# A decoder block on 8 cores: another order of x and weight transfers in the head, and squares added on GpSimd

## The diff under test

GpSimd asks for the second weight piece when x's first piece (phase 0, quarter 0) is in, and for the third and fourth together when quarter 1 of phase 1 is in. SyncE's queue waits for the third and the fourth piece before the first two transfers of x's phase 2, and for the seventh piece (the semaphore of slot 6) before the transfer of the convolution taps. GpSimd's program takes over the 12 additions of squares from VectorE, between its weight requests; the fifth piece follows quarter 0 of phase 3, the sixth and seventh quarter 2, and three more stand behind the last addition. Only blocks 0 and 1 are still interleaved by phases; block 2 does its four in a row. ScalarE's and VectorE's programs are reordered to match, and the masks of blocks 0 and 1 (`umask`), which the transfers of `u` wait for, are done within block 2.

```diff
-    order = [(0, 0), (0, 1), (1, 0), (1, 1), (0, 2), (1, 2), (2, 0), (2, 1), (2, 2), (0, 3), (1, 3), (2, 3)]
-    order += [(j, h) for j in range(3, NJ) for h in range(NP)]
+    order = [(0, 0), (0, 1), (1, 0), (1, 1), (0, 2), (1, 2), (0, 3), (1, 3)]
+    order += [(j, h) for j in range(2, NJ) for h in range(NP)]
 ...
 # TensorE
-        for h in range(2):
-            gg(0, h)
-            xsum(h)
-            gv(0, h)
+        gg(0, 0)
+        xsum(0)
+        gv(0, 0)
+        gg(0, 1)
+        gv(0, 1)
         gg(1, 0)
+        xsum(1)
         gg(1, 1)
         gv(1, 0)
         gv(1, 1)
         gg(0, 2)
-        xsum(2)
         gv(0, 2)
         gg(1, 2)
+        xsum(2)
         gv(1, 2)
-        for h in range(3):
-            gg(2, h)
+        gg(0, 3)
+        gv(0, 3)
         xsum(3)
-        for h in range(3):
-            gv(2, h)
-        for j in range(3):
-            gg(j, 3)
-            gv(j, 3)
+        gg(1, 3)
+        gv(1, 3)
 ...
 # GpSimd
-        e.wait_ge(d_x[0][2], 16)
+        def xadd(h, q):
+
+            n = 3 * h + q - 1
+            e.wait_ge(x_sq, 4 * h + q + 1)
+            if n:
+                e.wait_ge(x_add, n)
+            e.tensor_tensor(out=xacc[h % 2], in0=xacc[h % 2], in1=xsq[n % 2], op=ALU.add).then_inc(x_add, 1)
+
+
+        e.wait_ge(d_x[0][0], 16)
         load()
-        for h in (1, 2):
-            e.wait_ge(d_x[h][2], 16)
-            load()
-            e.wait_ge(d_w[2 * h], 16)
-            load()
+        for q in range(1, 4):
+            xadd(0, q)
+        e.wait_ge(d_x[1][1], 16)
+        load()
+        load()
+        for q in range(1, 4):
+            xadd(1, q)
+        for q in range(1, 4):
+            xadd(2, q)
+        e.wait_ge(d_x[3][0], 16)
+        load()
+        xadd(3, 1)
         e.wait_ge(d_x[3][2], 16)
         load()
         load()
-        e.wait_ge(d_x[3][3], 16)
-        load()
-        load()
+        xadd(3, 2)
+        xadd(3, 3)
+        for i in range(3):
+            load()
 ...
 # VectorE (its xadd and xpart are gone; xpart was xgain, then xadd where q > 0)
         for q in range(4):
-            xpart(0, q)
+            xgain(0, q)
         for q in range(3):
-            xpart(1, q)
+            xgain(1, q)
         xinv(0)
         gate_b(0, 0)
-        xpart(1, 3)
+        xgain(1, 3)
 ...
 # SyncE
         for h in range(NP):
             for q in range(4):
+                if h == 2 and q < 2:
+                    e.wait_ge(d_w[2 + q], 16)
                 e.dma_start(out=xT[:, h, 4 * q:4 * q + 4, :], in_=x_d[:, h, 4 * q:4 * q + 4, :]).then_inc(d_x[h][q], 16)
+        e.wait_ge(d_w[6], 16)
         e.dma_start(out=tab, in_=tab_d.rearrange("p (g e) -> p g e", g=32)).then_inc(d_tab, 16)
```

More of the change, by code:

```diff
@@ L467, in tensor_program @@
         gg(0, 2)
-        xsum(2)
         gv(0, 2)
         gg(1, 2)
+        xsum(2)
         gv(1, 2)
-        for h in range(3):
-            gg(2, h)
+        gg(0, 3)
+        gv(0, 3)
         xsum(3)
-        for h in range(3):
-            gv(2, h)
-        for j in range(3):
-            gg(j, 3)
-            gv(j, 3)
+        gg(1, 3)
+        gv(1, 3)
         e.wait_ge(x_std, 4)
-        for j in range(3, NJ):
+        for j in range(2, NJ):
             for h in range(NP):
@@ L487, in tensor_program @@
                 conv_b(0)
-            conv_b(j - 2)
+            if j >= 3:
+                conv_b(j - 2)
         conv_b(6)
@@ L913, in scalar_program @@
         xsquare(2, 0)
-        xsquare(2, 1)
         xstd(1)
         table(3, AF.Sigmoid)
+        xsquare(2, 1)
         sig_b(0, 1)
@@ L922, in scalar_program @@
         table(4, AF.Sqrt)
-        xsquare(3, 0)
-        xsquare(3, 1)
+        for q in range(3):
+            xsquare(3, q)
         xstd(2)
         table(5, AF.Sigmoid)
+        xsquare(3, 3)
         sig_b(0, 2)
         sig_b(1, 2)
[L929 to L932, removed]
         table(6, AF.Sqrt)
@@ L935, in scalar_program @@
         table(7, AF.Sigmoid)
[L936 to L939, removed]
+        sig_b(0, 3)
+        sig_b(1, 3)
         e.wait_ge(x_inv, 4)
@@ L942, in scalar_program @@
         e.wait_ge(x_g, 64)
-        for j in range(3, NJ):
+        for j in range(2, NJ):
             for h in range(NP):
                 sig_b(j, h)
+                if j == 2 and h == 1:
+                    umask(0)
+                    umask(1)
             umask(j)
@@ L948, in scalar_program @@
                 evict_b(0)
-            evict_b(j - 2)
+            if j >= 3:
+                evict_b(j - 2)
         evict_b(6)
@@ L1072, in xgain @@
                                 op0=ALU.mult).then_inc(x_g, 1)
[L1074 to L1080, removed]
         def xinv(h):
@@ L1104, in glu @@
                                    op0=ALU.add, op1=ALU.mult).then_inc(gv_dve, 1)
[L1106 to L1109, removed]
         for q in range(4):
-            xpart(0, q)
+            xgain(0, q)
         for q in range(3):
-            xpart(1, q)
+            xgain(1, q)
         xinv(0)
         gate_b(0, 0)
-        xpart(1, 3)
+        xgain(1, 3)
         glu(0, 0)
-        xpart(2, 0)
-        xpart(2, 1)
+        xgain(2, 0)
         xinv(1)
@@ L1125, in vector_program @@
         gate_b(1, 1)
-        xpart(2, 2)
-        xpart(2, 3)
+        xgain(2, 1)
         glu(1, 0)
+        xgain(2, 2)
         glu(1, 1)
-        xpart(3, 0)
-        xpart(3, 1)
+        xgain(2, 3)
+        for q in range(4):
+            xgain(3, q)
         xinv(2)
@@ L1136, in vector_program @@
         glu(1, 2)
[L1137 to L1142, removed]
-        xinv(3)
[L1144 to L1147, removed]
+        xinv(3)
+        gate_b(0, 3)
+        glu(0, 3)
+        gate_b(1, 3)
+        glu(1, 3)
+        for j in range(2, NJ):
             for h in range(NP):
```

## What the kernel has to compute

```python
n = rmsnorm(h, g_mix[i])
proj = jnp.einsum("bsd,dc->bsc", n, w_in[i])
a_h, a_b, a_c, glu_v, glu_g, gate_a, gate_b = jnp.split(proj, cuts, axis=-1)
...
bv, bg = jnp.split(b_glu[i], 2)
u = (glu_v + bv) * jax.nn.sigmoid(glu_g + bg)
v = causal_depthwise_conv(u, conf_dw_w[i]) + conf_dw_b[i]
...
```

## Baseline

| what | value |
|---|---|
| time, median of 3 runs | 1872.57 us (1869.75 to 2246.27) |
| profiled execution, its own time | 1874.2 us |
| span of its slowest core | 1872.6 us (all cores: 1865.4 to 1872.6) |
| mean granted TensorE clock, by core | 0.992 to 0.995 |
| TensorE (PE) busy | 1821.0 us, 97% |
| VectorE (DVE) busy | 645.7 us, 34% |
| GpSimd (POOL) busy | 532.2 us, 28% |
| ScalarE (ACT) busy | 354.0 us, 19% |
| weight pieces, transfers | 254 of 512 KB as written, median 7.0 us from issue to landing |
| x pieces, transfers | 16 of 528 KB, median 20.7 us from issue to landing |

### One profiled run, no edit

One profiled execution on the slowest core, in us unless ns is written; L12 is line 12 of the kernel. 1 busy time (PEld: TensorE's weight loads), 2 busy tenths in 40 slices (PEclk: granted clock), 3 DMA queues, 4 the chain that ended last, 5 costly groups with the idle time before them and its releaser, 6 DMA issues.

```text
span 1872.6 us, 26106 instructions; the slowest of 8 cores (1865.4 to 1872.6 us)
## 1 busy us (share of the span) xinstructions
PE 1821.0 (97%) x9526; PEld 939.3 (50%) x9526; DVE 645.7 (34%) x1000; ACT 354.0 (19%) x598; POOL 532.2 (28%) x562
## 2 busy tenths in 40 slices
PE   4999999999999999999999999999999999999996
PEld 3888556544444444444444444444444444444665
DVE  6522355422222221234213321322232132224677
ACT  5323002111111113320000000000000000026555
POOL 1577512111211124441221122012112211247332
PEclk9999999999999999999999999999999999999998
DMA  9644545433344339776345433634543454331413
GB/s 245 119 82 71 94 70 97 91 72 68 68 85 92 72 70 194 153 119 119 56 89 90 66 72 68 102 57 72 98 68 72 76 90 68 68 68 19 84 68 113
DMA packets 60364, 165.80 MB, mean 89 GB/s; under 512 B 8912, under 2 KB 23376, under 8 KB 60240
## 3 DMA queue, kind: packets, MB, share of 16 engines
q0 software_dynamic: 36720, 133.71, 41.9%
q1 hardware_dynamic: 23520, 30.42, 5.3%
HBM read 285.14 MB, written 8.39 MB: 157 GB/s over the span
## 4 chain that ended last, share of the span: by engine, by line
PE 88%; SPq 7%; DMA 2%; DVE 2%; issue 1%; ACT 0%; DVEq 0%; POOLq 0%; ACTq 0%
PE bank L394 58%; PE bank L598 16%; PE bank L579 6%; PE bank L647 5%; SPq L1354 5%; PE bank L427 2%; SPq L1348 2%; DMA big<-wflat 1%; DMA big<-x_ph 1%; DVE big L1295 1%; DMA big<-big 0%; DVE big L1300 0%; ACT big L1048 0%; DVE big L1314 0%; SPq L1338 0%
## 5 line engine op out<-in xcount | busy, mean ns | idle before, releaser
L394 PE MATMUL bank<-big 128*128 128x512 bf16 (+6 forms) x6308 | 1249.4, 358 | 18.5 <-DMA big<-wflat 9.3
L394 PEld LDWEIGHTS bank<-big 128*128 128x128 bf16 (+1 forms) x6308 | 622.2, 99 | 623.0 <-issue 26.5
L598 PE MATMUL bank<-big 128*128 128x512 bf16 x1408 | 318.3, 379 | 1.3 <-DVE big L1254 1.3
L703 POOL DMA_DIRECT2D big<-wflat x253 | 139.0, 555 | 360.5 <-PE bank L394 306.5
L819 POOL TENSOR_TENSOR big<-big 128x512 f32<-128x512 f32 x88 | 111.2, 1263 | 446.8 <-ACT big L1002 446.8
L598 PEld LDWEIGHTS bank<-big 128*128 128x128 bf16 x1408 | 137.7, 98 | 167.6 <-issue 1.7
L1002 ACT ACTIVATE big<-big 128x512 f32<-128x512 f32 x88 | 55.4, 629 | 785.7 <-DVE big L1267 785.7
L1279 DVE TENSOR_TENSOR big<-big,bank 128x512 f32<-128x512 f32 x192 | 132.0, 688 | 168.7 <-PE bank L394 168.6
L1270 DVE TENSOR_TENSOR big<-bank,big 128x512 bf16<-128x512 f32 x88 | 60.9, 692 | 243.1 <-PE bank L394 232.6
L1267 DVE TENSOR_TENSOR big<-bank,big 128x512 f32<-128x512 f32 x88 | 60.9, 692 | 233.3 <-PE bank L598 233.1
L647 PE MATMUL bank<-big 128*128 128x384 bf16 (+1 forms) x768 | 119.0, 308 | 1.2 <-DVE big L1279 1.2
(11 more groups left out here) (106 smaller groups left out, 786.9 us busy)
## 6 DMA issues: line engine op xcount, KB each, us to landing
big<-wflat POOLq DMA_DIRECT2D x254, 512.0 KB, 7.0
big<-x_ph SPq DMA_DIRECT2D x16, 528.0 KB, 20.7
big<-x_res SPq DMA_DIRECT2D x16, 512.0 KB, 4.3
out<-big SPq DMA_DIRECT2D x8, 768.0 KB, 3.5
big<-big SPq DMA_DIRECT2D x128, 16.5 KB, 3.9
big<-big SPq DMA_DIRECT2D x128, 16.0 KB, 3.1
out<-big SPq DMA_DIRECT2D x4, 512.0 KB, 3.6
big<-taps SPq DMA_DIRECT2D x1, 576.0 KB, 34.8
```

Of the source, the lines that this page charges most:

```text
L394: r = e.matmul(out, lhsT=l, rhs=rh, start=(i == 0), stop=(i == n - 1))
L598: r = e.matmul(bank[tt][:, :], lhsT=w[:, kc, :], rhs=hg(kc)[:, half[tt]], start=(kc == 0), stop=(kc == 15))
L703: e.dma_start(out=slots[SLOT_OF[i]], in_=w_d[:, i * SLOT:(i + 1) * SLOT]).then_inc(d_w[SLOT_OF[i]], 16)
```

## A guess before measuring

The head was taken as bound by transfers and their order: the fourth block starting near 75 instead of 85.24, less 1 to 2 us for GpSimd's slower adds, nets about 9 us, giving 1863.5 us, range 1857 to 1874.

## Measured

The edit cost 0.56% of the run time.

| | before | after |
|---|---|---|
| time, median of 5 runs | 1871.43 us | 1881.63 us |
| ratio of the undisturbed runs | 1 | 1.0056 (95% interval 1.0042 to 1.0069) |
| span of the slowest core in the profile | 1872.6 us | 1879.7 us |

The account below looks back on a forecast made before the run.

Parts of the forecast that it names:

- within 2%: Whole kernel: the time stays within 2% of before, chance 0.96; faster by over 2% 0.02, slower 0.02.
- the price of the additions: GpSimd's program in the head: twelve adds of about 2.6 us against VectorE's 1.25, 31 us in all; 1 to 2 us taken off.
- strongest way to the other side: Head: adds beside VectorE stretch to twice their length, last sum of squares and weight requests fall to about 75; kernel ends at 1880.
- The fifth to seventh weight pieces: GpSimd's weight requests behind the adds: pushed to about 46 to 49, still ahead of their use.
- where dense work would begin: TensorE at the end of the head: the fourth projection column block starts near 75 instead of 85.24.
- The weight pieces: Transfers in the head: pieces three and four asked for near 20 us, the fourth landing near 32 instead of 45.9.
- the remaining work: TensorE from 42 until the fourth block: about 31 us of work plus some 2 us of bank waits.

## Review

### Why the prediction was wrong

The forecast was 9 us faster, 1863.5 us in a range of 1857 to 1874; the measured time is 1881.63, 10 us slower than before. That it would stay within 2% held; the direction and the range did not.

**The main cause: VectorE's gains stand still while GpSimd adds.** The gains are 64 multiplications of x that TensorE's first matmuls need. With the additions put back on VectorE, GpSimd's weight requests still behind each sum and the new order kept, the kernel took 1871.24 us, a ratio to before of 1.0002 (0.9991 to 1.0013); with the change it is 1.0056 (1.0042 to 1.0069). So the whole loss hangs on where the additions run. In the trace of the change a gain that meets an addition ends 0.16 us after the addition does; the 64 gains take 37.1 us instead of 18.3, TensorE waits 22.0 us for them instead of 2.3, and the fourth column block (block 3), where dense work goes on as before, begins at 99.13 instead of 85.24, 13.9 us late. Throwaway additions on GpSimd that nobody waits for, beside sums made on VectorE, stretched the gains to 32.6 us and moved that point from 82.61 to 95.33, by 12.7 us, so it is not the slower sum that counts.

The page SBUF — State Buffer of the Trainium skill, section Who interferes with whom, says that GpSimd shares one pair of SBUF ports with VectorE, that `tensor_scalar` can run in a mode that takes this pair, and that whichever of the two issues first has the pair for its whole instruction while the other is fully blocked. The trace agrees with such a lock: a hold until the end of the addition, not a slower rate, with 0.16 us between the two ends.

**The step that failed first** was the price of the additions. They were counted as 12 slower instructions of 2.6 us, off VectorE's hands, and 1 to 2 us were taken off. Their own length was about right (2.45 us on average). What was missing is what they do to another engine. The prediction named additions running beside VectorE as its strongest way to the other side, and put the time there at 1880; but it let the additions stretch to twice their length, and in the trace they keep their 2.40 to 2.56 us while VectorE's gains stretch. So it is luck that 1880 lies so near the measured time. The fifth to seventh weight pieces were asked for at 57.9 to 61.5 and not at 46 to 49, but TensorE didn't wait for them, as forecast.

**The step that failed second** was where dense work would begin. The weight pieces came out as forecast: the third and fourth were asked for at 23.3 and 23.9 instead of about 20, the fourth landed at 31.8 where 32 was forecast, and TensorE's wait for it is gone. But TensorE was to go through the remaining work, 31 us and 2 of waits, from 42 on, when x's third phase would be there. In the kernel with the additions back on VectorE it began on that phase at 43.19, then waited twice for gains, 2.17 and 2.18 us, and ran dense only from 51.14. What was left then took 31.5 us, without the phase's first 16 matmuls, so the sum itself was about right. Of the phase's 16 gains the first four waited for x, 2.24 us until 36.58; the others, at 43.18, 46.42 and 49.67, waited for no transfer. They stood in VectorE's program behind the reciprocal root and the gates of the earlier phases, and between them stood two additions of 1.25 us. So block 3 began at 82.61 rather than near 75, 2.6 us ahead of before and not 10. The prediction counted TensorE and the transfers in this stretch and left out VectorE's order.

**What was left was given back on the slowest core.** The masks of blocks 0 and 1 are done within block 2, and the convolution of block 1 waited 3.06 us for the transfers of `u`, 1.56 more than before; its first 36 matmuls behind that wait took 5.76 us instead of 4.10, at a mean granted clock of 0.69 instead of 1.00 (0.50, the lower level of 1.2 GHz, for the 2.8 us right after the wait). The 2.6 us less these two, 1.56 and 1.66, leave nothing. It wasn't so on every core: on three of the eight, block 4 began at 103.2 to 105.4 against 107.8 to 110.2 on the cores of before, and these three ended at 1862.5 to 1863.0 us, ahead of every core of before (1865.4 to 1872.6). The kernel's time is that of its slowest core.

**Why the additions cost so much more in the new order.** Moved to GpSimd in the old order alone, they held the gains up as much (40.6 us in all) and cost 2.5 us, ratio 1.0015 (1.0004 to 1.0026). There TensorE's wait for the fourth weight piece shrank from 7.35 us to 2.74, and so hid 4.6 us. The change took that wait away and put the held gains in its place. Of the 13.9 us by which block 3 was late on the slowest core, 1.5 came back as the convolution no longer waited for `u`. In the two profiles the slowest core ended 7.1 us late (10 in the medians of the runs): a further 3 us or so are a wait of 3.4 us for a transfer that the slowest core of the kernel before had later on, and that no core of the changed kernel had beyond 0.5. The last 2 us were not traced.

### What to carry to other kernels

Before work goes to GpSimd, look at what VectorE does in the same stretch. Here a multiplication with one input from SBUF and an addition with two stood still beside GpSimd's additions, and operations with an operand in PSUM ran on. Price a moved instruction by whom it holds up, and not by its own length. Where a wait is taken away, look for the next queue in line, here VectorE's program order, before counting the wait's full length as a gain.

### What the runs showed of the hardware

A 2.42 us addition on GpSimd held a 0.35 us `tensor_scalar` of VectorE until 0.16 us after its own end, and between additions that followed each other closely just one or two gains came through. Where GpSimd issued weight requests and then an addition, one gain even took 3.34 us. VectorE's own additions, two inputs from SBUF, were held as well, 1.89 us instead of 1.25 at the most beside the throwaway additions; there GpSimd's took up to 3.72 us, so it can be the one to wait.

Not every VectorE instruction is held. The gate's product with an operand in PSUM took 0.42 to 0.43 us in all its 32 executions, beside GpSimd's work or not. A reciprocal that reads and writes SBUF alone ran at its usual 1.80 us beside GpSimd's multiplications of bf16, in the trace of the change:

```profile
81.44 8.37 POOL L753 TENSOR_TENSOR big<-big 128x1152 bf16<-128x1152 bf16 x4 [0.85 <-PE bank L394]
...
81.97 1.80 DVE L1092 RECIPROCAL big<-big 128x264 f32<-128x264 f32 x1 [2.63 <-ACT big L900]
```

So working on SBUF alone doesn't decide it; which of VectorE's instructions are held was not tested further. Which mode of VectorE the gains ran in is not shown by any record here.
